# Depthwise convolution of a decoder's second layer: part of the taps on ScalarE and GpSimd, part of the last block on TensorE by diagonals

## The edit

Blocks 1 and 3 leave VectorE and TensorE: for each tap ScalarE multiplies the rows by the tap (two instructions, one for the prompt and one for the sequences), into one of three buffers, and GpSimd adds the product to one of two sums (`add_taps`). The first two taps of a block go to the sums directly. Block 1 was VectorE's, block 3 TensorE's. Block 6 stays with TensorE, its rows now moved by SyncE's queue. Of block 7 VectorE keeps 15 taps, ScalarE and GpSimd take 6, and TensorE 10, each a diagonal of 128 x 128 that ScalarE makes and that reads the windows in place (`split_taps`). ScalarE's instructions stand in the order in which the diff has them, and a scaling waits for the addition that used its buffer three taps earlier.

```diff
-        PE_CONVS, SPLIT, DVE_TAPS = (3, 6), C - 1, 15
+        PE_CONV, POOL_CONVS, SPLIT = 6, (1, 3), C - 1
+        DVE_TAPS, POOL_TAPS, PE_TAPS = 15, 6, 10
+        assert DVE_TAPS + POOL_TAPS + PE_TAPS == KB
...
-        DVE_CONVS = [j for j in range(C) if j not in PE_CONVS]
+        DVE_CONVS = [j for j in range(C) if j != PE_CONV and j not in POOL_CONVS]
...
+        products_by_pool = [lnp[:].rearrange("p a d -> p (a d)")[:, q * T:(q + 1) * T] for q in range(3)]
+        assert 3 * T <= 2 * D
+        pool_sums = {j: (mixT[:, j, :], pool_odd) for j in POOL_CONVS} | {SPLIT: (sig[(SPLIT + 1) % 2], pool_odd)}
+        POOL_RANGES = {j: range(KB) for j in POOL_CONVS} | {SPLIT: range(DVE_TAPS, DVE_TAPS + POOL_TAPS)}
...
+        glu_of = {j: glu[0] for j in DVE_CONVS} | {POOL_CONVS[0]: glu[2], POOL_CONVS[1]: glu[1], PE_CONV: glu[2]}
...
-        GATES_IN = {0: {22: 1}, 1: {22: 2}, 2: {4: 3, 22: 4}, 4: {22: 5}, 5: {8: 6, 22: 7}}
...
+        GATES_IN = {0: {16: 1, KB: 2}, 2: {16: 3, KB: 4}, 4: {17: 5}, 5: {6: 6, 27: 7}}
...
+        SUMMED = [0, 1, 2, 4, 3, 5, 6, 7]
+        EARLY_SUMS = 4
...
+                    if n == SEQ_EXP[1]:
+                        lay_rows()
...
-                        sp.wait_ge(diag_used, QUADS_BY[2])
+                        sp.wait_ge(diag_used, QUADS)
...
+                def scale_taps(j, ks):
+
+                    u, first = glu_of[j], POOL_RANGES[j][0]
+                    if j == SPLIT:
+                        act.wait_ge(spread, len(DVE_CONVS))
+                    for k in ks:
+                        scale = dict(scale=cf_tap(k, j)) | (dict(bias=conv_b(j)) if k == 0 else {})
+                        if k - first < 2:
+                            out = pool_sums[j][(k - first) % 2]
+                            if k == first and j in POOL_CONVS:
+                                act.wait_ge(hist_read, 3 + POOL_CONVS.index(j))
+                            if k > first and j != POOL_CONVS[0]:
+                                before = POOL_CONVS[0] if j == POOL_CONVS[1] else POOL_CONVS[1]
+                                act.wait_ge(tap_added, summed_by[before])
+                        else:
+                            q = through_buffers.index((j, k))
+                            out = products_by_pool[q % 3]
+                            if q >= 3:
+                                act.wait_ge(tap_added, added_by[through_buffers[q - 3]])
+                        if j == SPLIT:
+                            last = nc.scalar.activation(seqs(out, DS), window_of[j][:, :, k:k + DS], ACT.Identity, **scale)
+                        else:
+                            nc.scalar.activation(out[:, 0:NP], u[:, k:k + NP], ACT.Identity, **scale)
+                            last = nc.scalar.activation(seqs(out[:, NP:T], DS), seqs(u[:, WB:LB], WN)[:, :, k:k + DS],
+                                                        ACT.Identity, **scale)
+                        last.then_inc(tap_scaled, 1)
...
-                for j in range(C):
-                    if j in PE_CONVS:
-                        b = PE_CONVS.index(j)
-                        if b:
-                            act.wait_ge(rows_stored, STORED_BY[b - 1])
-                        nc.scalar.copy(seqs(glu[2][:, WB:LB], WN)[:, :, 0:HB], history_of(j)).then_inc(hist_read, 1)
-                        sigmoid(j + 1)
-                        act.wait_ge(glu_done, j + 1)
-                        keep_state(j, seqs(glu[2][:, WB:LB], WN)[:, :, HB:WN])
-                        continue
-                    if j == 5:
-                        read_pe_conv(0)
-                        load_ln_params(i + 2)
-                    spread_windows(j)
-                    if j + 1 < C:
-                        sigmoid(j + 1)
+                first, second = POOL_CONVS
+                spread_windows(0)
+                lay_history(first)
+                lay_history(second)
+                sigmoid(1)
+                keep_rows(first)
+                scale_taps(first, range(0, 4))
+                sigmoid(2)
+                scale_taps(first, range(4, 11))
+                spread_windows(2)
+                scale_taps(first, range(11, 14))
+                sigmoid(3)
+                scale_taps(first, range(14, 20))
+                keep_rows(second)
+                scale_taps(first, range(20, 25))
+                sigmoid(4)
+                scale_taps(first, range(25, KB))
+                spread_windows(4)
+                scale_taps(second, range(0, 5))
+                sigmoid(5)
+                scale_taps(second, range(5, 11))
+                spread_windows(5)
+                scale_taps(second, range(11, 15))
+                sigmoid(6)
+                lay_history(PE_CONV)
+                scale_taps(second, range(15, 21))
+                keep_rows(PE_CONV)
+                act.wait_ge(g_done, 2 * SPLIT - 2)
+                for q in range(PE_TAPS):
+                    made = nc.scalar.activation(split_diags[:, q], ident[:], ACT.Identity,
+                                                scale=cf_tap(KB - PE_TAPS + q, SPLIT))
+                    if q == PE_TAPS // 2:
+                        scale_taps(second, range(21, 24))
+                made.then_inc(split_diag_ready, 1)
+                scale_taps(second, range(24, 26))
+                sigmoid(7)
+                scale_taps(second, range(26, KB))
                 act.wait_ge(g_done, 2 * C)
-                for n in range(EARLY_SQUARES):
+                square(0)
+                square(1)
+                spread_windows(SPLIT)
+                taps = POOL_RANGES[SPLIT]
+                scale_taps(SPLIT, taps[0:4])
+                square(2)
+                square(3)
+                scale_taps(SPLIT, taps[4:])
+                square(4)
+                square(5)
+                read_pe_conv()
+                for n in (6, 7):
...
+                load_ln_params(i + 2)
...
+            def add_taps(j):
+
+                even, odd = pool_sums[j]
+                first = POOL_RANGES[j][0]
+                for k in POOL_RANGES[j][2:]:
+                    own = pool_sums[j][(k - first) % 2]
+                    pool.wait_ge(tap_scaled, scaled_by[j, k])
+                    if added_by[j, k] > 2:
+                        pool.wait_ge(tap_added, added_by[j, k] - 2)
+                    src = products_by_pool[through_buffers.index((j, k)) % 3]
+                    nc.gpsimd.tensor_tensor(own, own, src, ALU.add).then_inc(tap_added, 1)
+                pool.wait_ge(tap_added, summed_by[j] - 1)
+                nc.gpsimd.tensor_tensor(even, even, odd, ALU.add).then_inc(tap_added, 1)
...
-                    lay_diags(0)
-                    pool.wait_ge(hist_read, 3)
-                    pool.wait_ge(glu_done, PE_CONVS[0] + 1)
-                    store_rows(0)
-                    lay_rows(0)
-                    lay_diags(1)
-                    lay_diags(2)
-                    pool.wait_ge(hist_read, 4)
-                    pool.wait_ge(glu_done, PE_CONVS[1] + 1)
-                    store_rows(1)
-                    lay_rows(1)
-                    pool.wait_ge(hist_read, 5)
-                    pool.wait_ge(glu_done, C)
-                    store_rows(2)
-                    lay_rows(2)
+                    lay_diags()
+                    for j in (*POOL_CONVS, SPLIT):
+                        add_taps(j)
...
+            def split_taps():
+
+                pe.wait_ge(split_diag_ready, 1)
+                pe.wait_ge(sig_done, C)
+                pe.wait_ge(spread, len(DVE_CONVS))
+                v = window_of[SPLIT]
+                for q in range(PE_TAPS):
+                    k = KB - PE_TAPS + q
+                    for a in range(2):
+                        last = nc.tensor.matmul(seqs(ps[:, B_SPLIT + a, 0:HALF], DS), split_diags[:, q],
+                                                v[:, a * NG // 2:(a + 1) * NG // 2, k:k + DS],
+                                                start=q == 0, stop=q == PE_TAPS - 1)
+                last.then_inc(split_summed, 1)
...
             pe.wait_ge(glu_done, C - 1)
-            for j in order[:EARLY_SQUARES]:
+            for j in order[:EARLY_SUMS]:
                 sum_values(j)
-            conv_taps(1)
+            conv_taps()
+            split_taps()
             pe.wait_ge(glu_done, C)
-            for j in order[:EARLY_SQUARES]:
+            for j in order[:EARLY_SUMS]:
                 sum_squares(j)
-            conv_taps(2)
-            for j in (5, 6, 7):
+            for j in order[EARLY_SUMS:]:
                 sums, squared_sums = sum_values(j), sum_squares(j)
             sums.then_inc(sums_done, 1)
             squared_sums.then_inc(vars_done, 1)
...
-                    if j == PE_CONVS[1]:
-                        dve.wait_ge(rows_stored, STORED_BY[0])
-                        dve.wait_ge(keep_b, PE_CONVS[0] + 1)
+                    if j == PE_CONV:
```

(175 more changed lines are left out.)

## The computation

```python
def conformer_conv_mixer(h, hist, w1, b1, conv_w, conv_b, ln_g, ln_b, w2, b2):
    ag = jnp.einsum("btd,de->bte", h, w1) + b1
    a, g = jnp.split(ag, 2, axis=-1)
    full = jnp.concatenate([hist.astype(h.dtype), a * jax.nn.sigmoid(g)], axis=1)
    c = causal_dwconv(full, conv_w) + conv_b          # 31 taps for each of 1024 channels
    c = jax.nn.silu(layer_norm(c, ln_g, ln_b))        # over the channels
    y = jnp.einsum("btc,cd->btd", c, w2) + b2
    return y, full[:, -(CF_WIDTH - 1):]
```

## Where the time went without the edit

| what | value |
|---|---|
| median of 3 runs | 1157.48 us (1155.21 to 1159.36) |
| the profiled execution | 1156.13 us, span 1154.4 us |
| busy over the span: PE, DVE, ACT, POOL | 88%, 55%, 30%, 21% |
| from 596 to 743 us (147 us): busy DVE, ACT, POOL | 139.65, 32.35, 25.28 us |
| DMA rate in the slices 750 to 779 and 779 to 808 us | 14 and 37 GB/s |

### Its profile

One profiled execution on the slowest core, in us unless ns is written; L12 is line 12 of the kernel. 1 busy time (PEld: TensorE's weight loads), 2 busy tenths in 40 slices (PEclk: granted clock), 3 DMA queues, 4 the chain that ended last, 5 costly groups with the idle time before them and its releaser, 6 DMA issues.

```text
span 1154.4 us, 16917 instructions
## 1 busy us (share of the span) xinstructions
PE 1012.5 (88%) x5509; PEld 622.2 (54%) x5509; DVE 632.8 (55%) x1148; ACT 350.9 (30%) x512; POOL 242.3 (21%) x374
## 2 busy tenths in 40 slices
PE   6999998973998798879999999989749999998787
PEld 6999997852333232324577777748523333333232
DVE  3323236556454454432739999795564564563427
ACT  3232225112343343330321122471123443442320
POOL 5344443001122121113410132000011212211130
PEclk9999999995999899999999999999959999999899
DMA  9452202069999999986713333500699998999955
GB/s 287 138 179 74 74 3 109 37 242 375 369 410 415 406 407 404 410 329 268 258 41 116 106 112 93 172 14 37 252 365 402 419 413 329 365 419 403 384 193 194
DMA packets 74782, 289.24 MB, mean 251 GB/s; under 512 B 15435, under 2 KB 33983, under 8 KB 48959
## 3 DMA queue, kind: packets, MB, share of 16 engines
q1 hardware_dynamic: 58312, 242.63, 54.2%
q0 software_dynamic: 12320, 26.51, 7.0%
q10 hardware_dynamic: 4103, 19.47, 4.6%
HBM read 279.01 MB, written 28.63 MB: 267 GB/s over the span
## 4 chain that ended last, share of the span: by engine, by line
PE 45%; DMA 26%; DVE 18%; SPq 4%; issue 3%; ACT 2%; DVEq 0%; ACTq 0%; POOL 0%; POOLq 0%
PE ps L1166 13%; DMA ring<-in_moe_w_down_dram 13%; DMA ring<-in_moe_w_up_dram 9%; PE ps L1365 9%; PE ps L1193 9%; DVE arena L1986 4%; DVE ring L1986 4%; PE ps L1380 4%; PE ps L1285 3%; SPq L518 2%; PE ps L1180 1%; PE ps L1351 1%; DMA arena<-x_rows_dram,now 1%; PE ps L1234 1%; DMA ring<-in_x_sample_dram 1%
## 5 line engine op out<-in xcount | busy, mean ns | idle before, releaser
L1365 PE MATMUL ps<-arena 128*64 128x512 f32 x1152 | 268.8, 621 | 36.1 <-DVE arena L1847 33.9
L1365 PEld LDWEIGHTS ps<-arena 128*64 128x64 f32 x1152 | 86.4, 143 | 213.5 <-issue 159.8
L1846 DVE COPY arena<-ring 128x1024 f32 x144 | 99.2, 689 | 108.1 <-SPq L600 44.9
L1380 PE MATMUL ps<-arena 128*64 128x512 f32 x576 | 131.5, 598 | 21.2 <-DVE arena L1863 21.2
L1180 PE MATMUL ps<-arena,ring 128*128 128x296 f32 x512 | 128.7, 413 | 2.3 <-SPq L536 1.5
L1166 PE MATMUL ps<-hT_hi,w_hi 128*128 128x296 f32 x384 | 115.2, 300 | 2.2 <-POOL w_lo L1000 1.6
L720 ACT COPY arena<-ring 128x1024 f32 x72 | 75.1, 1044 | 136.3 <-PE ps L1380 53.4
L1166 PE MATMUL ps<-hT_lo,w_hi 128*128 128x296 f32 x384 | 115.3, 300 | 0.0
L1166 PE MATMUL ps<-hT_hi,w_lo 128*128 128x296 f32 x384 | 114.9, 299 | 0.0
L1180 PEld LDWEIGHTS ps<-arena,ring 128*128 128x128 f32 x512 | 96.9, 190 | 32.7 <-issue 1.9
L1847 DVE COPY arena<-ring 128x1024 f32 x144 | 98.8, 686 | 0.0
(11 more groups left out here) (295 smaller groups left out, 1428.0 us busy)
## 6 DMA issues: line engine op xcount, KB each, us to landing
ring<-in_moe_w_gate_dram SPq DMA_DIRECT2D x64, 1024.0 KB, 8.2
ring<-in_moe_w_up_dram SPq DMA_DIRECT2D x64, 1024.0 KB, 10.4
ring<-in_moe_w_down_dram SPq DMA_DIRECT2D x64, 1024.0 KB, 10.9
ring<-in_sc_w_in_dram SPq DMA_DIRECT2D x12, 1024.0 KB, 11.9
ring<-y_rows_dram ACTq DMA_DIRECT2D x6, 1024.0 KB, 7.2
ring<-in_cf_w_pw_dram SPq DMA_DIRECT2D x4, 1536.0 KB, 15.6
ring<-in_sc_w_out_dram SPq DMA_DIRECT2D x2, 2048.0 KB, 7.8
x_rows_dram<-ring ACTq DMA_DIRECT2D x8, 512.0 KB, 3.0
```

The costliest lines, as they stand in the source:

```text
L1365: ins = nc.tensor.matmul(ps[own, B_GU, :], xT_e[:, k, own], w_gu[:, x, c, i * 2 * F:(i + 1) * 2 * F], start=(k == 0), stop=(k == C - 1))
L1380: ins = nc.tensor.matmul(ps[own, B_Y + half, :], hidT[:, k, own], w_dn[:, x, k, half * DH:(half + 1) * DH], start=(k == 0), stop=(k == FK ...
L1846: nc.vector.tensor_copy(as_gu(w_gu[:, 0, c, :]), gu_chunk(ranks[0], c))
```

## A guess before measuring

The prediction took VectorE's tap-to-tap chain to bound the convolution stage: 85 us of GpSimd additions, less 9 under gates, less 23.6 for the removed block, about +51 us, giving 1208 us, range 1172 to 1236.

## Measured

The kernel now needs 3.7% more time.

The changed kernel takes 1199.76 us in the median of 4 runs (1198.75 to 1203.5), against 1156.35 (1154.79 to 1159.36) for the kernel before: a ratio of 1.0374, 95% interval 1.035 to 1.0398, or 43.4 us more.

The account below looks back on a forecast made before the run.

Parts of the forecast that it names:

- take turns: In the convolution stage, GpSimd's additions and VectorE's taps, each reading two SBUF tiles, run one at a time and add up.
- The price of an addition of 592 columns: GpSimd's additions in the convolution stage: 1.13 to 1.46 us each, 74 to 95 us for 65, say 85.
- The eight gates: VectorE's gates in the convolution stage, which read PSUM, about 1 us each: they cover some 9 us of GpSimd's additions.
- A block of 23.6 us is removed from the path: Convolution stage: one full block of 31 taps without its gate leaves VectorE, taking 23.6 us off the path.
- The 20 matmuls of the ten diagonal taps: TensorE's added work in the convolution stage, left off the path with ScalarE's scalings, so given no time in the sum.
- The strongest other way: Rival for the convolution stage: additions slip between VectorE's taps, the saved block shows whole, about 1134 us; faster 0.11.
- Nothing gives the delay back: After the convolution stage the next weights are already there and wait, so no later stretch recovers the added time.
- ScalarE's order keeps GpSimd from being left for later: Scalings hang on additions through three buffers; sigmoids and window copies VectorE needs stand behind them; no separate size given.

## Afterwards

### Why the prediction was right in the direction and close in the size

The forecast was 1208 us (1172 to 1236), and 1199.76 was measured, 43.4 us more than before where +51 was forecast. The main cause is the one forecast: GpSimd's additions and VectorE's taps both read two tiles of SBUF and take turns. 30 such additions, put into the old kernel where nobody waits for them, made it 34.8 us slower, and while they ran a tap came every 1.93 us in place of 0.75; with the taps' second input moved to PSUM in three blocks of the changed kernel, taps and additions overlapped in full there and the stage took 35 us less.

- The price of an addition of 592 columns, 1.13 to 1.46 us, and of 65 of them, some 85. Right: with VectorE idle they came every 1.3 us, which makes 84.5. What one takes from VectorE is a little less, 1.08 in the changed kernel and 1.18 in the run of the old kernel with 30.
- The eight gates were to cover some 9 us of it, so that VectorE loses 76. This is the term that was mis-sized. VectorE lost some 63 us ahead of gate 7, with which VectorE makes the last block's rows. The taps grew by 41 us, 5 of them behind gate 7; the merges of a block's two sums and its first two products by 6 (17.1 us for the fifteen of them; at the old means of 0.78, 0.61 and 0.81, 11.0); and it stood idle 17.3 us longer for window copies and 3.5 for the gates' inputs (41 − 5 + 6 + 17.3 + 3.5 = 62.8). Five of the 65 additions belong to the last block and run after gate 7, where TensorE's matmuls end last. Of the 60 ahead of it only 35 made a tap longer; some 15 ran while VectorE stood idle, the rest under gates or against merges and first products. So the nearness of the sum is in part luck: a third of the loss is waiting, for which it had no term of its own. Seven gates, not eight, fall in the stage, as gate 0 comes ahead of the first tap product, and 85 − 9 − 23.6 is 52.4, not 51.
- A block of 23.6 us is removed from the path. Only so long as VectorE sets the end. Here it did, up to gate 7. Of the 62.8 us, less 23.6, plus the 3.7 by which gate 7 stands five taps later in its block, 42.9 remain, and counted from the first tap product gate 7 did come 43.1 us later (162.8 us after it, before 119.7).
- The 20 matmuls of the ten diagonal taps are off the path. This missed: they stand in the chain with 13.03 us. It cost next to nothing in this kernel, as the tail from gate 7 to the last sum was 27.4 us before and is 27.95 now.
- The strongest other way, in which the block saved shows whole, 1134 us. That way was not open. With the additions cut from 592 columns to 16, which left the taps at 0.83 us, the stage was only 3.6 us shorter than the old one, TensorE's products, sums and diagonal taps ending last; by that, free additions would have brought about 1154 (an estimate, the old time less 3.6). The old kernel's own row hints at it: TensorE was busy 144.10 of the stage's 147.10 us.
- Nothing gives the delay back. Right: the time after the last channel sum is 411.57 us, before 411.70.
- ScalarE's order keeps GpSimd from being left for later. Right as a part of it: the scalings hold three products, so a waiting addition (9.21 us at first) stops them, and window copies and sigmoids behind them. The order alone is a small part, though: with the additions cut to 16 columns only 7.4 of the 17.3 us of waiting for window copies were left, and 5.5 of these come of the change having put two gates at the ends of blocks, so that the next block's window copies (2.74 us of waiting each) follow with nothing for VectorE to do meanwhile. The prediction had no term for that.

### What to carry to other kernels

Work moved from VectorE to GpSimd is no relief where both read SBUF with two inputs: price it as if it ran on VectorE, at GpSimd's pace (here 1.08 to 1.18 us for an addition that takes 1.3 alone), and look in the old trace for one place where the two meet. A second input in PSUM, where the layout allows it, lets them run side by side (taps of 0.82 us beside additions of 1.23 to 1.45). Before a saving on the busiest engine is counted in full, ask which engine ends last once it is gone; here, with the additions cut to 16 columns, TensorE left 3.6 of 23.6 us.

### What was not expected of the hardware

Taking turns is not always one by one. In the changed kernel three additions that were issued into taps without a gap were passed by all of these: they took 9.21 us at 612.15, 11.12 at 655.62 and 7.61 at 708.06, each time until the merge at the block's end. Three others got in at the next tap (633.35, 683.75 and 763.74); they were issued within the first three taps of a block, the passed ones later in it. Once GpSimd had got in, it took every second turn, a whole block long where 30 additions ran beside the old kernel's taps (a tap every 1.93 us for the 20 taps ahead of the gate). The Trainium skill ("SBUF — State Buffer", section "SBUF: two separate sides") gives the ports that VectorE and GpSimd share to the instruction that starts first, for its whole length. The trace agrees that the other waits, with the 1.80 to 2.01 us of such taps, and adds that a waiting addition may have to let more than ten taps pass. What decides between the two patterns was not tried.

Two tiles as inputs are not the whole condition either. The first two products of a block read one tile of SBUF and scalars of the channels, and they were held too: 1.45 and 1.50 us at 716.46 and 717.84, against 0.59 and 0.53 at 632.16 and 632.66.
